# A new issue order for the first stage of two expert layers, with the one-hot rows apart from their matmuls

### What is the reference?

```python
def peer_layer(xn, w_pq, sub_keys, expert_u, expert_v):
    ...
    qp = (xt @ w_pq).reshape(t, PEER_HEADS, 2, PEER_QDIM // 2)
    scores = jnp.einsum('thpd,hpkd->thpk', qp, sub_keys).astype(jnp.float32)
    s_top, i_top = lax.top_k(scores, PEER_TOPK)
    cand = (s_top[:, :, 0, :, None] + s_top[:, :, 1, None, :]).reshape(t, PEER_HEADS, PEER_TOPK * PEER_TOPK)
    cand_idx = (i_top[:, :, 0, :, None] * PEER_NKEYS + i_top[:, :, 1, None, :]).reshape(t, PEER_HEADS, PEER_TOPK * PEER_TOPK)
    best, pos = lax.top_k(cand, PEER_TOPK)
    idx = jnp.take_along_axis(cand_idx, pos, axis=-1)
    gate = jax.nn.softmax(best, axis=-1).astype(xn.dtype)
    ...
        u = expert_u[ib]
        h = jax.nn.gelu(jnp.einsum('lkd,ld->lk', u, xb), approximate=False)
        return jnp.einsum('lk,lkd->ld', gb * h, expert_v[ib])
```

### Which lines change?

- `peer_order` walks VectorE and TensorE side by side through a table of durations and writes the list from that. The list now has entries of its own for `split_lo` ("lo"), for the one-hot rows ("hot", apart from "spread", the matmuls) and for the step that splits the gates after the turn of a block ("route", 6 us of table time behind the turn).
- `split_lo` of a unit, and the load of the unit that follows it into its slot, are placed 2 us of table time after the unit two before it was used; before, they stood at the ups of the unit ahead.
- The searches over 16 groups of scores are cut into two halves of 8; two other pieces of "pick" are cut too.
- The one-hot rows wait for the routes of their own block of tokens, not of the last block.
- Five half units stand behind the last spreading; before, there were six, with the last two "spread" entries among the first of them. The first quarter of the last two stores of gates gets semaphores of its own; the fetch of group 0 waits for these and the fetch of group 8 for the rest.

The diff, cut to its core:

```diff
         def peer_order():
 
 
-            at_u, slot, owed, debt = 0, 0, 0.0, 0.0
-            costs = [3.0] * 5 + [2.4] + [1.6] * 5 + [4.8, 3.1, 1.4, 3.1, 8.0]
-            one_step, one_dot, early = 1.45, 1.4, 92
-            pace = (NB * sum(costs) + STEPS * one_step + SLOTS * one_dot) / LAST
-            while_choosing = early / ((NB - 1) * sum(costs))
-            while_spreading = (SLOTS - early) / ((STEPS - 2) * one_step)
-
-            def due(cost, late):
-                nonlocal at_u, slot, owed, debt
-                owed += cost
-                if chosen:
-                    debt += cost * (while_spreading if late else while_choosing)
-                while True:
-                    if owed >= pace:
-                        owed -= pace
-                        if at_u < LAST:
-                            yield "up", at_u // 2, at_u % 2, late
-                            at_u += 1
-                    elif debt >= 1 and slot < SLOTS:
+            low, dot, hot, half_unit, step, tail = 2.25, 1.2, 2.4, 4.3, 0.95, 5
+            picks = [(0, 0, 1.6), (0, 1, 1.6), (1, 0, 2.15), (1, 1, 2.15), (2, 0, 2.15), (2, 1, 2.15), (3, 0, 1.6), (3, 1, 1.6),
+                     (4, 0, 2.15), (4, 1, 2.15), (5, 0, 1.4), (6, 0, 1.2), (7, 0, 1.7), (8, 0, 1.7), (9, 0, 1.2), (10, 0, 1.7),
+                     (11, 0, 3.6), (11, 1, 1.25), (12, 0, 3.0), (13, 0, 1.25), (14, 0, 3.0), (15, 0, 0.3), (15, 1, 0.9)]
+            out = []
+            dve = pe = 0.0
+            unit = half = slot = spreads = 0
+            lows, route = 1, None
+            low_at, used_at, hot_at = {0: 0.0}, {}, {}
+
+            def run_pe(until):
+                nonlocal pe, unit, half, spreads
+                while pe < until:
+                    sp = hot_at[spreads] + 0.6 if spreads in hot_at else 1e9
+                    may = unit in low_at and unit < NU and (2 * unit + half < 2 * NU - tail or spreads == STEPS)
+                    start = max(pe, min(sp, low_at[unit] if may else 1e9))
+                    if start >= until:
+                        return
+                    if sp <= start:
+                        out.append(("spread", spreads, 0))
+                        spreads += 1
+                        pe = start + step
+                        if spreads == STEPS:
+                            out.extend([("spread", STEPS, 0), ("spread", STEPS + 1, 0)])
+                    else:
+                        out.append(("up", unit, half))
+                        pe = start + half_unit
+                        if half:
+                            used_at[unit] = pe
+                            unit += 1
+                        half = 1 - half
+
+            def put(kind, x, y, cost):
+                nonlocal dve, lows, route
+                while lows <= NU and (lows < 2 or dve >= used_at.get(lows - 2, 1e9) + 2.0):
+                    out.append(("lo", lows, 0))
+                    dve += low
+                    low_at[lows] = dve
+                    lows += 1
+                    run_pe(dve)
+                if route is not None and dve >= route[1]:
+                    out.append(("route", route[0], 0))
+                    dve += 0.5
+                    route = None
+                if kind is not None:
+                    out.append((kind, x, y))
+                dve += cost
+                run_pe(dve)
+
+            share, debt = 92 / ((NB - 1) * sum(c for _, _, c in picks)), 0.0
+            for tb in range(NB):
+                for i, h, cost in picks:
+                    put("pick", tb, (i, h), cost)
+                    if tb:
+                        debt += cost * share
+                    while debt >= 1:
                         debt -= 1
-                        yield "dot", slot, 0, 0
+                        put("dot", slot, 0, dot)
                         slot += 1
-                        owed += one_dot
-                    else:
-                        break
-
-            chosen = False
-            for tb in range(NB):
-                for i, cost in enumerate(costs):
-                    yield "pick", tb, i, 0
-                    yield from due(cost, False)
-                yield "turn", tb, 0, 0
-                chosen = True
-            for _ in range(2):
-                owed -= pace
-                yield "up", at_u // 2, at_u % 2, False
-                at_u += 1
+                    if tb and (i, h) == (15, 0):
+                        debt -= 1
+                        put("dot", slot, 0, dot)
+                        slot += 1
+                out.append(("turn", tb, 0))
+                if tb:
+                    route = (tb, dve + 6.0)
+            share, debt = (SLOTS - slot) / (STEPS - 3), 0.0
             for i in range(STEPS):
-                yield "spread", i, 0, 0
-                yield from due(one_step, True)
+                while spreads <= i - 3:
+                    put(None, 0, 0, 0.1)
+                put("hot", i, 0, hot)
+                hot_at[i] = dve
+                debt += share
+                while debt >= 1 and slot < SLOTS:
+                    debt -= 1
+                    put("dot", slot, 0, dot)
+                    slot += 1
             while slot < SLOTS:
-                yield "dot", slot, 0, 0
+                put("dot", slot, 0, dot)
                 slot += 1
-            for i in range(2):
-                yield "up", at_u // 2, at_u % 2, False
-                at_u += 1
-                yield "spread", STEPS + i, 0, 0
-            while at_u < 2 * NU:
-                yield "up", at_u // 2, at_u % 2, False
-                at_u += 1
+            while unit < NU or lows <= NU:
+                put(None, 0, 0, 0.1)
+            return out
 
         order = list(peer_order())
-        late = {u for kind, u, j, x in order if kind == "up" and j == 0 and x}
+        last_spread = order.index(("spread", STEPS + 1, 0))
+        ups_behind = [x for x in order[last_spread:] if x[0] == "up"]
 
         class Peer:
...
-                        if a not in late and b == 0:
-                            load(e, w, U[tag + "u", a] + R + 1)
-                        if b == 0 and a:
-                            self.keep(e, w, a - 1)
-                        if a in late and b == 1:
-                            load(e, w, U[tag + "u", a] + R + 1)
-                        if (a, b) == (NU - 2, 0):
-                            self.fetch(e, w, 0)
+                for kind, a, b in order:
+                    if kind == "lo":
+                        load(e, w, U[tag + "u", 0] + a + R)
+                    if (kind, a, b) == ups_behind[2]:
+                        self.fetch(e, w, 0)
+                    if kind == "up" and b == 0 and a:
+                        self.keep(e, w, a - 1)
...
             def store(self, e, w, u, m):
                 gs = slice(8 * m, 8 * m + 8)
-                s = dm_g[u % 2]
+                s = (dm_gf if u >= GROUPS - 2 and m == 0 else dm_g)[u % 2]
                 w.wait_ge(*self.pt("spread", 4 * u + 3))
                 e.dma_start(gbuf[gs, :, u, :].rearrange("g p n -> p g n"),
                             self.GS[u % 2].rearrange("p (g j) t -> p g (j t)", j=4)[:, gs, :]).then_inc(
-                                s.sem, s.up((self.tag, "g", u), by=16))
+                                s.sem, s.up((self.tag, "g" if s is dm_g[u % 2] else "g_first", u), by=16))
 
             def fetch(self, e, w, g):
                 if g == 0:
                     w.wait_ge(*self.pt("spread", STEPS - 1))
-                    w.wait_ge(*self.pt("g", GROUPS - 2))
-                    w.wait_ge(*self.pt("g", GROUPS - 1))
+                    for u in (GROUPS - 4, GROUPS - 3):
+                        w.wait_ge(*self.pt("g", u))
+                    for u in (GROUPS - 2, GROUPS - 1):
+                        w.wait_ge(*self.pt("g_first", u))
+                if g == 8:
+                    for u in (GROUPS - 2, GROUPS - 1):
+                        w.wait_ge(*self.pt("g", u))
                 if g >= 3:
                     w.wait_ge(*self.pt("g_used", g - 3))
                 s = dm_gl[g % 3]
...
-                for kind, a, b, _ in order:
-                    if kind == "up":
-                        if b == (1 if a in late else 0):
-                            split_lo(e, w, U[tag + "u", a] + 1)
+                for kind, a, b in order:
+                    if kind == "lo":
+                        split_lo(e, w, U[tag + "u", 0] + a)
                     if kind == "pick":
-                        self.pick(e, w, a, b)
+                        self.pick(e, w, a, *b)
                     if kind == "turn" and a == 0:
                         self.number(e, w)
                     if kind == "dot":
                         self.dot(e, w, a)
-                    if kind == "turn" and a:
+                    if kind == "route":
                         key = (tag, "rt", a)
...
-                    if kind == "spread" and a < STEPS:
```

(35 more changed lines are left out.)

### What did one profiled run look like?

How to read it: one execution, slowest core, us unless ns; L and a number is a source line. 1 busy time by engine, 2 the same in 40 slices (tenths; PEclk the granted TensorE clock), 3 DMA queues, 4 the chain that set the end, 5 groups by cost and what they waited for, 6 DMA issues and landing times. The chain is left out here.

```text
span 3443.8 us, 46427 instructions
## 1 busy us (share of the span) xinstructions
PE 3311.3 (96%) x18703; PEld 2918.5 (85%) x18703; DVE 2667.5 (77%) x4619; ACT 1394.7 (40%) x1902; POOL 794.3 (23%) x532
## 2 busy tenths in 40 slices
PE   8999999999999899999999999899999899999998
PEld 7968578889999898888887876899999898888887
DVE  5556556369998996888888697669999896888888
ACT  4324542333333674333333535333333574333333
POOL 0000000004434331333331000003434330333332
PEclk9999999999999999999999999999999999999999
DMA  7302154238888998999996210327898999999996
GB/s 251 122 29 78 50 177 159 92 117 309 310 308 317 298 356 313 370 369 355 358 366 237 80 50 11 112 100 286 303 322 298 308 346 341 353 357 362 364 357 245
DMA packets 330794, 855.56 MB, mean 248 GB/s; under 512 B 22545, under 2 KB 188353, under 8 KB 297426
## 3 DMA queue, kind: packets, MB, share of 16 engines
q1 hardware_dynamic: 256850, 584.12, 48.7%
q0 software_dynamic: 73728, 268.47, 20.9%
HBM read 746.58 MB, written 105.93 MB: 248 GB/s over the span
## 5 line engine op out<-in xcount | busy, mean ns | idle before, releaser
L293 PE MATMUL ps<-ht_hi,parts 128*128 128x384 f32 (+2 forms) x5088 | 1371.0, 347 | 29.8 <-DVE parts L276 29.5
L293 PEld LDWEIGHTS ps<-ht_hi,parts 128*128 128x128 f32 x5088 | 933.6, 190 | 77.9 <-DVE parts L276 41.6
L276 DVE TENSOR_TENSOR parts<-ring,parts 128x2048 fp32r<-128x2048 f32 (+1 forms) x317 | 724.1, 2284 | 340.3 <-ACT parts L268 339.9
L268 ACT ACTIVATE parts<-ring 128x2048 fp32r<-128x2048 f32 (+1 forms) x317 | 606.6, 1914 | 813.2 <-PE ps L1526 676.3
L293 PE MATMUL ps<-ht_lo,parts 128*128 128x384 f32 (+2 forms) x2544 | 876.0, 344 | 0.0
L335 ACT ACTIVATE scr<-ps 128x384 f32<-128x384 f32 (+2 forms) x497 | 240.5, 504 | 936.7 <-PE ps L293 484.8
L1890 POOL DMA_INDIRECT scr<-in_p_rows_u,cst x256 | 401.9, 1570 | 893.0 <-DVE scr L1760 571.6
L1890 POOL DMA_INDIRECT scr<-in_peer_v,cst x256 | 376.7, 1471 | 751.8 <-DVE xres L1777 605.5
L1526 PE MATMUL ps<-parts,ht_lo 128*128 128x512 f32 x2304 | 527.4, 389 | 0.0
L1526 PE MATMUL ps<-parts,ht_hi 128*128 128x512 f32 x2232 | 511.1, 389 | 0.0
L1526 PEld LDWEIGHTS ps<-parts,ht_lo 128*128 128x128 f32 x2304 | 432.5, 188 | 89.7
(11 more groups left out here) (264 smaller groups left out, 2608.1 us busy)
## 6 DMA issues: line engine op xcount, KB each, us to landing
ring<-in_peer_u SPq DMA_DIRECT2D x128, 1024.0 KB, 7.6
ring<-in_peer_v SPq DMA_DIRECT2D x128, 1024.0 KB, 7.7
hbuf<-scr SPq DMA_DIRECT2D x128, 384.0 KB, 8.7
gbuf<-scr SPq DMA_DIRECT2D x96, 512.0 KB, 7.9
scr<-gbuf SPq DMA_DIRECT2D x64, 768.0 KB, 9.3
scr<-hbuf SPq DMA_DIRECT2D x64, 768.0 KB, 11.7
ring<-in_w_in SPq DMA_DIRECT2D x35, 1024.0 KB, 5.4
xres<-in_w_ada SPq DMA_DIRECT2D x24, 512.0 KB, 5.4
```

The lines of the kernel that those rows point to most:

```text
L268: e.activation(halves(m)[0], slot_view(m)[:, 0:units[m][0]], ACT.Copy).then_inc(A.sem, A.up(("hi", m)))
L276: e.tensor_tensor(lo, slot_view(m)[:, 0:units[m][0]], hi.bitcast(F32), ALU.subtract).then_inc(V.sem, V.up(("lo", m), ("slot", m)))
L293: ins = e.matmul(ps, l, r, start=(i == 0), stop=(i == n - 1))
```

### What were the times without the change?

| | |
|---|---|
| median of three runs | 3446.51 us |
| span of the profiled execution | 3443.8 us |
| TensorE busy | 3311.3 us (96%) |
| VectorE busy | 2667.5 us (77%) |
| ScalarE busy | 1394.7 us (40%) |
| GpSimd busy | 794.3 us (23%) |
| mean granted TensorE clock | 0.985 of full speed |

### Did it help?

Run time went up by 0.68%.

The kernel after took 3470.85 us (median of four, 3465.47 to 3473.58) beside 3447.18 us for the kernel before. The ratio is 1.0068, with a 95% interval of 1.0055 to 1.0080, so 23.7 us slower where 37 us faster was forecast.

What follows compares the result with a forecast made beforehand. TensorE was taken to set the pace in the experts' first stage, with VectorE nearly as full. The terms -36 - 3 + 2 = -37 us gave about 3409 us, range 3388 to 3432 us.

Steps and rivals of the forecast that it cites:

- It puts the subtraction where it is first possible.: Experts' first stage, VectorE's queue: the 2.29 us subtraction no longer placed where its matmuls are issued; part of the 36 us gain.
- a few more queue waits, about 2 us: Cost set against the gains: some microseconds for a few more queue waits, +2 us in all.
- VectorE has little slack.: First stage: subtractions, dots and one-hot rows take 420 us of each layer's roughly 600, so some waits stay.
- Two thirds of the waits for low parts and one-hot rows go, 36 us.: TensorE's waits in the first stage, both layers: 0.65 x 55.2 = 36 us were to go.
- A third of the 8.2 us at the turn to the second stage goes, 3 us.: TensorE's wait for the first weighed rows where the second stage begins: 3 us of 8.2 us were to go.
- The way to the other side: VectorE blocks at subtractions not ready, 0.2 us at each of 128 units: +26 less 3 us, about 3469 us; slower 0.04.

### Why was the prediction wrong?

The main cause is shown: in three places of the new order an instruction that must wait stands at the head of an engine's queue, or behind an instruction that must wait. They are the exponential of the gates, the first subtraction of the stage, and the subtractions of low parts while the gates are spread. The first two made the kernel slower: with them put right it took 3441.98 us, 5.3 us less than the kernel before (3447.24 us beside it) and 28.9 us less than the 3470.85 us of the change. The third held back the gain that was forecast: with all three put right the kernel took 3413.55 us, 31 us below the kernel before (3444.52 us beside it). TensorE's waits for low parts and one-hot rows, of which two thirds were to go, stood at 54.6 us after the change, where they were 55.2 us.

- **"It puts the subtraction where it is first possible."** This step failed: most of the forecast gain hung on it. The table has it due 2.0 us after its buffer is free. In the spreading, ScalarE's evictions of about 2 us stand ahead of the 1.94 us high part, so VectorE stood idle for 15.3 us in 11 waits in the first layer (5.8 us in 4 before), with one-hot rows to make that TensorE then waited for (31.2 us over both layers, 25.3 before). With the delay in that stretch at 4.3 us the kernel took 3449.35 us, 21.5 us less; with the other two mended as well it gave 28.4 us. The list worked out with that delay also has 8 to 10 entries of TensorE in other places, and this share was not tried apart. "First possible" was read from the buffer alone; it is also set by the queue of the engine that makes the input.
- **The searches cut in two, and "a few more queue waits, about 2 us".** This step failed: cutting the searches had no cost of its own in the sum, and no row stood behind the 2 us. The last piece of a block's search was cut between its subtraction and its sum, and the exponential on ScalarE was issued at the second half; in two of the four blocks of a layer the list put an up between the halves, so the exponential stood behind the eviction of that up. VectorE's waits for the exponential went from 5.7 to 30.6 us over both layers, and TensorE got six new waits of 3.1 us (18.6 us). With the exponential issued at the first half the two waits fell to 14.4 and 6.2 us, and the kernel took 3452.49 us, 18.4 us less. In the other blocks an up stands directly ahead of both halves, and there the wait stayed. The kernel before took 3467.85 us, 20.6 us more, when only its exponentials were put behind the next up, at all eight turns.
- **The start of the stage was not looked at.** The new order puts the first subtraction at its head without a condition. VectorE stood 19.2 us for the high part in the first layer and 17.1 us in the second (9.3 and 5.2 us before), with 7.5 us of search behind it in its queue. With four search pieces put first the kernel took 3461.09 us, 9.8 us less; part of this can come from entries that moved later in the list.
- **"VectorE has little slack."** This was right, and the prediction did not draw its consequence: time that VectorE loses standing in its queue shows in the end time. With 15 us of search moved ahead of the wait at the start of the stage, over two layers, the time fell by 9.8 us; with 16.2 us of waits for the exponential gone (30.6 less 14.4) it fell by 18.4 us.
- **Two thirds of the waits for low parts and one-hot rows go, 36 us.** Even with all three places mended 55.2 us of waits became 27.0 (21.6 + 5.4), 28 us less, so one half. That this kernel comes within 6 us of the forecast gain is in part luck: TensorE's busy time also fell, by 19 us (3311.3 to 3292.2), a term that the sum does not have and whose cause stays open, and 12 us more went to the turn to the second stage.
- **A third of the 8.2 us at the turn to the second stage goes, 3 us.** It went the other way, to 11.5 us and, with all mended, 20.4 us. In the first layer of the kernel after, six stores of gates and one save of an up lie in the transfer queue from 1328.5 us on, ahead of the first fetch, which was issued at 1348.5 us; the last one-hot rows had started at 1330.4. That the longer wait comes from having five half units behind the spreading, where the kernel before has seven behind its last one-hot rows, is argued from this and wasn't tried.
- **The way to the other side** was named rightly as a mechanism: VectorE blocks at a subtraction whose high part is not ready and what stands behind it waits too. It was given a chance of 0.04. That its 3469 us lies so near to the 3470.85 us is chance: it took 0.2 us of loss at every one of 128 units, while the loss sits in three places, one of them an exponential and not a subtraction. No row was read of how long after its buffer was free a high part came in the spreading; VectorE's waits for it showed in the kernel before too, 1.0 to 2.2 us each.

Where the time went, from the traces, for the first layer. "Two mended" has the first subtraction and the exponential put right, the last column the later subtractions too. The choosing runs from the first up to the first one-hot rows, the spreading from there to the last ones, the tail from there to the second stage. A half unit is one up of 24 matmuls.

| | before | after | two mended | all three |
|---|---|---|---|---|
| first up starts, us | 721.3 | 722.4 | 719.5 | 720.0 |
| first one-hot rows | 1119.4 | 1120.1 | 1101.7 | 1102.3 |
| last one-hot rows | 1311.0 | 1330.4 | 1310.1 | 1296.9 |
| second stage | 1349.3 | 1362.6 | 1343.4 | 1331.2 |
| half units in choosing, spreading, tail | 90, 31, 7 | 88, 35, 5 | 88, 35, 5 | 88, 35, 5 |
| TensorE idle in choosing, us | 16.7 | 22.1 | 10.4 | 12.5 |
| TensorE idle in spreading | 12.7 | 14.7 | 13.6 | 4.4 |
| TensorE idle in the tail | 4.4 | 6.5 | 8.7 | 9.8 |

The lengths alone mislead, as the change moves four half units into the spreading, some 17 us of TensorE's work. By TensorE's idle time, the kernel after lost 5.4 us in the choosing against the kernel before, and about 2 us each in the spreading and the tail. The two edits took 15.5 us off the choosing (397.7 to 382.2 us), the third 13.8 us off the spreading (208.4 to 194.6 us); each left the other stretch nearly as it was.

### What carries over to other kernels?

When one list orders several engines, a piece of work has a place in each queue, and moving or cutting it on one engine moves what other engines issue at the same entry: look, for every hand-over, at what stands ahead of the producer in its own queue, as an exponential of 0.31 us behind an eviction, a few times in each layer, cost 18 to 21 us here. A model that orders by durations has to hold every engine that makes an input. This one held VectorE and TensorE and left out ScalarE and the transfers: at two of the three places the input stood behind ScalarE's evictions, and at the start of the stage ScalarE itself waited 3.7 us for a transfer before it made the high part. In the spreading a slightly late consumer was safer than an early one: 2.3 us more delay there went with 21.5 us less in the end.

### What was not expected of the hardware?

- The function change is not what costs. A table load took 1.28 us and the exponential 0.31 us in every kernel, yet VectorE's eight waits for them grew from 5.7 us to 43.3 us in the kernel before by their place alone, and to 30.6 us in the kernel after.
- The gains of the first two edits add up (18.4 + 9.8 = 28.2 us, 28.9 us together). The third gave 28.4 us on top of them and 21.5 us alone; with four runs of a kernel that spread over 7 to 8 us, this difference is hardly clear of noise.
- Each edit acted in its own stretch. In the first layer the choosing went from 397.7 us to 389.4 us with the exponential earlier, to 390.0 us with the first subtraction later, and to 382.2 us with both; with the later subtractions in the spreading alone it stayed at 398.3 us.
